# Three norm sums of each attention head, as two rounded-fp32 products each

## The chip, the cores and the metric

The kernel runs on one core of a Trainium2 chip. The metric is the device time of one execution in microseconds (us). One launch computes a whole layer of a hybrid trunk: 256 tokens of width 2048, one layer.

## The reference, cut to what matters

The layer is a mixer, a mixture of experts and a gated embedding. The change touches the mixer alone, in which eight heads are worked off one after the other. For each head there are three branches, and each needs norms of vectors over the head dimension of 128:

```
def rms_norm(x, gain, eps=1e-6):
    y = x * lax.rsqrt(jnp.mean(x * x, axis=-1, keepdims=True) + eps)
    return y * gain
def l2_norm(x, eps=1e-6):
    return x * lax.rsqrt(jnp.sum(x * x, axis=-1, keepdims=True) + eps)

# stick-breaking branch (sb):      q = rms_norm(q, q_gain) * d**-0.5 ; k = rms_norm(k, k_gain)
# gated delta net (dn):            q = l2_norm(q) * d**-0.5          ; k = l2_norm(k)
# sliding-window branch (sw):      q = rms_norm(q, q_gain)      (its two keys: once, before the heads)
```

After the three branches, a gated sum of their outputs goes through w_out. Then come the experts (all 32 have their weights streamed from HBM), and then the embedding gate.

## The kernel before

**Layout.** In the head stage channels lie on the 128 partitions and tokens along the free dimension. The head's q and k of the stick-breaking branch are the 512 columns of `raw_sb`, those of the delta net the first 512 columns of `cv` (after convolution and silu), the sliding-window q the 256 columns of `raw_sw`. A norm is a sum over partitions, so it is a matrix product of squares with a 128x128 matrix of ones: every partition of the result holds the sum. ScalarE squares, TensorE multiplies by `ones` into PSUM bank 5, ScalarE takes `(sum*scale + eps) ** -0.5` as Ln and Exp (`inverse_root`, two activations), and VectorE scales q and k with that. These are plain fp32 products; the profile shows each as two matmul instructions.

**Order of a head.** Each engine has its own program, a loop over heads 1 to 7 that calls `mix`, and a last `mix` for head 8 outside of the loop. While head n goes through its mixer, TensorE also computes the input projections of head n+1: eight tiles of 128 columns, each 16 rounded products of 512 columns (L570) and 16 of 256 (L573), cut into 32 pieces `dense(0)` to `dense(31)`. Those pieces stand between the small products in an order written out by hand. In the last head the pieces are those of the first gates (L748). A rounded product works on operands of type fp32r: `hi = round(x)`, written by ScalarE, and `lo = x - hi`, written by VectorE or GpSimd (L1397, L478), which also rounds as it is stored.

**The start of `mix` on each engine**, which is the place of the change:

TensorE does `dense(0)` to `dense(3)`, waits for `sb_sq`, does the first sum (L583), two transposes (L585), `dense(4)`, waits for `dn_sq` and for `sb_rt` (bank 5 has been read by then), does the second sum (L590), `dense(5)`, waits for `dn_rt` and `sw_sq`, does the third sum (L594), then `dense(6)`, `dense(7)` and the products with the normed q and k. A last sum of the head (L708) is the norm of the delta net's output.

ScalarE, all through the helper `f` (L1056), does three squares, loads the table that holds Exp and Ln (L1060), and then works the two roots `sb_rt` and `dn_rt`:

```
f(sq_sb, raw_sb[...], ACT.Square).then_inc(sem("sb_sq"), 1)      # wait: raw, 8n-2
f(sq_dn, cv[:, 0:2 * S], ACT.Square).then_inc(sem("dn_sq"), 1)   # wait: dn_silu
f(sq_sw, raw_sw, ACT.Square).then_inc(sem("sw_sq"), 1)           # wait: raw, 8n
load_exp_ln()
inverse_root(r_sb, bank[5][:], 1.0 / P).then_inc(sem("sb_rt"), 1)   # wait: sb_ss
inverse_root(r_dn, bank[5][:], 1.0).then_inc(sem("dn_rt"), 1)       # waits: head, dn_ss
```

VectorE copies two small things (L1496, L1497), waits for `sb_rt` and scales q and k (L1501, L1502), waits for `dn_rt` and scales the delta net's (L1505, L1506).

**Other places.** SyncE issues all DMAs; each weight load waits until TensorE is through with the slot (`tile_mm`, `unit_mm`, then `mused` for the experts). The temporaries `sq_*` and `r_*` are slices of the SBUF tensor `ring`, handed out by `tmp`; the profile names them all `ring`.

Of the kernel before, what the change touches and what calls it, by code (L numbers as in the profile page):

```python
# [16 lines left out]
F32R = mybir.dt.float32r  # L17
I32 = mybir.dt.int32
ALU = mybir.AluOpType
ACT = mybir.ActivationFunctionType  # L20
# [3 lines left out]
P = 128  # L24
D = 2048
KT = D // P
S = 256
# [55 lines left out]
def hybrid_trunk(nc, x, p, mix_norm, w_in, swa_q_norm, swa_k_norm, swa_sinks, sb_q_norm, sb_k_norm, dn_conv,  # L83
# [3 lines left out]
    with ctx:  # L87
        def sb(name, shape, dt=F32):
            return ctx.enter_context(nc.sbuf_tensor(name, shape, dt))
# [20 lines left out]
        def sem(name):  # L110
            name = base.get(name, (name, 0))[0]
            if name not in sems:
                sems[name] = ctx.enter_context(nc.semaphore(name))
            return sems[name]

        def event(name, n):

            name, before = base.get(name, (name, 0))
            return sem(name), n + before


        ring_at = -(-nc.sbuf_base // 32) * 32
# [5 lines left out]
        mo_at = -(-nc.sbuf_base // 32) * 32  # L128
# [9 lines left out]
        slot = [ring[:, 2048 * s:2048 * s + 2048].rearrange("p (t n) -> p t n", t=KT) for s in range(8)]  # L138
        arenas = [[ring, 16384, 24576], [mo, 0, 4096]]

        def tmp(n):
            for a in arenas:
                if a[1] + n <= a[2]:
                    a[1] += n
                    return a[0][:, a[1] - n:a[1]]
            raise MemoryError(n)

        cv, ex = tmp(768), tmp(768)
        sq_sb, r_sb, qk_sb, qk_dn, vt_sw, sq_dn, r_dn = (tmp(512) for _ in range(7))
        am, smx = tmp(384), tmp(384)  # L150
        r_sw = tmp(256)
        za, sp = tmp(384), tmp(384)
        sq_sw, q_sw, decT, attnT, vb = (tmp(256) for _ in range(5))
        pT = tmp(384)
        kbg, kdec, eG, nwT, state = (tmp(P) for _ in range(5))
        pm, n21 = (tmp(P).rearrange("p (t n) -> p t n", t=TT) for _ in range(2))
# [1 line left out]
        ez, v_sw, vn, raw_z, raw_sw, raw_v, v_sb = (tmp(256) for _ in range(7))  # L158
# [4 lines left out]
        vt_sw = vt_sw.rearrange("p (g n) -> p g n", g=2)  # L163
        raw_sb = sb("raw_sb", [P, 2, S])
# [7 lines left out]
        head = sb("head", [P, NF, NH])  # L172
# [10 lines left out]
        ident, ones, nones, negL, upper = (sb(n, [P, P]) for n in ("ident", "ones", "nones", "negL", "upper"))  # L183
        scan_masks = sb("scan_masks", [P, 4 * P])
        capdn, nmask, cumc, sufc = (scan_masks[:, P * i:P * i + P] for i in range(4))
        pin = scan_masks[:].rearrange("p (j n) -> p j n", j=2)
        capsb, masksw = sb("capsb", [P, 3, P]), sb("masksw", [P, 3, P])
        iota = sb("iota", [P, NSLOT + WIN])
        ioi = xnT[:, :, :].rearrange("p t s -> p (t s)")[:, 0:NSLOT + WIN].bitcast(I32)

# [18 lines left out]
        sw = tail[:, 512:768].rearrange("p (t s) -> p t s", t=TT)  # L209
# [40 lines left out]
        bank = [ctx.enter_context(nc.psum_tensor(f"bank{i}", [P, 512], F32)) for i in range(8)]  # L250
# [244 lines left out]
        def _(pe):  # L495
            mm = pe.matmul
# [45 lines left out]
            for k0 in range(0, KT, 4):  # L542
                for i, x_ in enumerate(x_parts):
                    for j in range(4):
                        m = mm(bank[7][32 * j:32 * j + 32, 0:S], abw[:, k0 + j, :], x_[:, k0 + j, :], start=(k0 + i == 0),
                               stop=(k0 == KT - 4 and i == 1))
# [8 lines left out]
            def wide(h, q, hold=None):  # L555


                s = q // 4
                p, to = s % PAIRS, bank[s % 2]
                if q % 4 == 0:  # L560
                    if not (isinstance(h, int) and 8 * h + s < 2):
                        pe.wait_ge(*event("raw", 8 * h + s - 1))
                    pe.wait_ge(*event("w_hi", 8 * h + s + PRO + 1))
                for i in range(*PIECES[q % 4]):
                    if i == KT:
                        pe.wait_ge(*(event("v_lo", 4 * h + s // 2 + 4) if s % 2 == 0 else event("w_lo", 4 * h + s // 2 + 2)))
                    if hold and i == PIECES[q % 4][1] - 1:
                        hold()
                    if i < KT:
                        m = mm(to[:].rearrange("p (a n) -> p a n", a=2), wh[p][:, i, :], xhl[:, :, i, :], start=(i == 0), stop=False,  # L570
                               skip_group_check=True)
                    else:
                        m = mm(to[:, 0:S], wl[p][:, i - KT, :], xh[:, i - KT, :], start=False, stop=(i == 2 * KT - 1),  # L573
                               skip_group_check=True)
                if q % 4 == 3:
                    m.then_inc(sem("tile_mm"), 1)

            def mix(m, n, dense):
# [1 line left out]
                for q in range(4):  # L580
                    dense(q)
                pe.wait_ge(*event("sb_sq", n))
                mm(bank[5][:], ones[:], sq_sb, start=True, stop=True).then_inc(sem("sb_ss"), 1)  # L583
                for t in range(TT):
                    m_ = pe.transpose(bank[2][:, t * P:t * P + P], raw_v[:, t * P:t * P + P], ident[:])  # L585
                m_.then_inc(sem("sb_vT"), 1)
                dense(4)
                pe.wait_ge(*event("dn_sq", n))
                pe.wait_ge(*event("sb_rt", n))
                mm(bank[5][:], ones[:], sq_dn, start=True, stop=True).then_inc(sem("dn_ss"), 1)  # L590
                dense(5)
                pe.wait_ge(*event("dn_rt", n))
                pe.wait_ge(*event("sw_sq", n))
                mm(bank[5][:, 0:S], ones[:], sq_sw, start=True, stop=True).then_inc(sem("sw_ss"), 1)  # L594
                dense(6)
                dense(7)

# [14 lines left out]
                for t in range(TT):  # L612
                    mm(bank[7][:, t * P:t * P + P], qk_dn[:, S + t * P:S + t * P + P], qk_dn[:, S + t * P:S + t * P + P],
                       start=True, stop=True)
# [28 lines left out]
                for r in range(6):  # L643
                    dense(13 + r, lambda: (pe.wait_ge(*event("dn_round", 6 * n - 5 + r)),
                                           pe.wait_ge(*event("dn_roundp", 6 * n - 5 + r))))
                    for t in range(TT):
# [4 lines left out]
                        for i, rows_ in enumerate(BLOCKS):  # L651
                            if r == 0:
                                m_ = mm(pow_psum[rows_, t, 0, :], pm[rows_, t, :], nT[rows_, t, CH * i:CH * i + CH],
                                        start=True, stop=True)
# [67 lines left out]
            for q in range(5, 32):  # L722
                wide(0, q)
                if q % 2 == 0 and q // 2 - 3 < 8:
                    i = q // 2 - 3
                    pe.wait_ge(*event("diag", i + 1))
                    if i >= 2:
                        pe.wait_ge(*event("diag_bc", i - 1))
                    mm(bank[4 + i % 2][:], ones[:], (cv if i % 2 == 0 else ex)[:, 0:512], start=True, stop=True)\
                        .then_inc(sem("diag_mm"), 1)  # L730
            with pe.Fori(1, NH) as h:
                mix(h - 1, h, lambda q, hold=None: wide(h, q, hold))

# [25 lines left out]
            def first_gates(q, hold=None):  # L759
# [8 lines left out]
                while at < end:  # L768
                    b = min(end, at // 24 * 24 + 24)
                    gate_unit(i, at // 24, at % 24, b - at // 24 * 24, hold if b == end else None)  # L770
                    at = b

            mix(NH - 1, NH, first_gates)

            def gate(i):
# [278 lines left out]
        def _(act):  # L1054
            def f(out, in_, func, **kw):
                return act.activation(out, in_, func, **kw)  # L1056

            def load_exp_ln():

                act.add_instruction(mybir.InstLoadActFuncSet(act_func_set_id=EXP_LN_SET, name=nc.get_next_instruction_name(),  # L1060
                                                             engine=mybir.EngineType.Activation))
# [17 lines left out]
            def hi(h, s):  # L1079

                p, before = s % PAIRS, 0 if isinstance(h, int) and h < 0 else 1 + 2 * h + s // PAIRS
                act.wait_ge(*event(f"full{p}", 16 * (before + 1)))
                f(wh[p][:], slot[p], ACT.Copy).then_inc(sem("w_hi"), 1)
# [16 lines left out]
            act.wait_ge(*event("tile_mm", 4))  # L1100
            f(sq_dn, bank[1][:], ACT.Copy).then_inc(sem("v_raw"), 1)
            hi(0, 0)
            act.wait_ge(*event("abT", 1))
            f(abT, bank[7][:, 0:S], ACT.Copy).then_inc(sem("abT_sb"), 1)
            act.wait_ge(*event("vT", 1))
# [21 lines left out]
            def mix(n, evac, hi, sigmoid_conv):  # L1127
                act.drain()
                act.wait_ge(*event("raw", 8 * n - 2))
                f(sq_sb, raw_sb[:, :, :].rearrange("p a s -> p (a s)"), ACT.Square).then_inc(sem("sb_sq"), 1)  # L1130
                act.wait_ge(*event("dn_silu", n))
                f(sq_dn, cv[:, 0:2 * S], ACT.Square).then_inc(sem("dn_sq"), 1)
                act.wait_ge(*event("raw", 8 * n))
                f(sq_sw, raw_sw, ACT.Square).then_inc(sem("sw_sq"), 1)
                load_exp_ln()
                act.wait_ge(*event("sb_ss", n))
                inverse_root(r_sb, bank[5][:], 1.0 / P).then_inc(sem("sb_rt"), 1)
                evac(0)
                act.wait_ge(*event("head", n))
                act.wait_ge(*event("dn_ss", n))  # L1140
                inverse_root(r_dn, bank[5][:], 1.0).then_inc(sem("dn_rt"), 1)
                hi(2)
# [86 lines left out]
            with act.Fori(1, NH) as h:  # L1229
                mix(h, lambda s: None, lambda s: hi(h, s), lambda: conv_sig(h + 1))  # L1230
# [24 lines left out]
            def o_hi(b):  # L1255
                f(oh[:, b, :, :], outs[:, b, :, :], ACT.Copy).then_inc(sem("o_hi"), 1)

            mix(NH, lambda s: o_hi(s - 4) if s in (4, 5) else None, unit_hi, lambda: sig(0))
            unit_hi(10)
            act.wait_ge(*event("head", NH + 1))  # L1260
# [99 lines left out]
        def _(dve):  # L1360
            tt, ts, stt = dve.tensor_tensor, dve.tensor_scalar, dve.scalar_tensor_tensor

            def nxt():

                dve.drain()  # L1365
# [127 lines left out]
            def mix(n, next_tap, next_silu, lo, evac):  # L1493
                one = ds(n - 1, 1)
                dve.drain()
                dve.tensor_copy(hs[:], head[:, 0:F_CONV, one].rearrange("p f a -> p (f a)"))  # L1496
                dve.tensor_copy(v_sw, vt_sw[:, ds((n - 1) // 4, 1), :].rearrange("p a s -> p (a s)"))  # L1497
                nxt()

                dve.wait_ge(*event("sb_rt", n))  # L1500
# [109 lines left out]
            with dve.Fori(1, NH) as h:  # L1610
                mix(h, lambda j: tap(j, h + 1), lambda: silu(h + 1), lambda s: lo(s % PAIRS, 8 * h + s + PRO) if s % 2 == 0 else None,
                    lambda s: add_halves(s, h))
# [293 lines left out]
```

## Time and profile before

| | us |
|---|---|
| median of 3 runs | 2091.62 (2090.89 to 2092.83) |
| the profiled execution | 2090.36 |
| its span, first to last instruction | 2088.6 |
| TensorE matmul busy | 1773.0 (85%) |
| VectorE / ScalarE / GpSimd busy | 899.3 / 684.9 / 194.7 |
| the eight heads | about 105 to 600 of the span |
| gates, branches, output projection | about 600 to 1050 |
| experts | about 1068 to 1990, the DMA engines full |

How to read it: the page gives each engine's busy time, the chain of waits that ended last (at each step to what released it), and groups of instructions by line and shape. PE is TensorE, PEld its weight loads, DVE VectorE, ACT ScalarE, POOL GpSimd, SPq SyncE's queue. In the timeline a row is: start us, duration us, engine, line, operation, output<-inputs, number of instructions in the row, and in square brackets the engine's idle time just before it and what ended it. A duration of several instructions reaches from the first one's start to the last one's end. Ln is a row that reads `bank,epsb`, the Exp after it one `ring<-ring`.

### The profile page before, as it was taken

To read this page: it belongs to the slowest core of one execution; us is meant where nothing else is said; L and a number is where in the kernel's file an instruction comes from. 1 tells how busy PE (TensorE), PEld (TensorE's weight loads), DVE (VectorE), ACT (ScalarE), POOL (GpSimd) and SP (SyncE) were. 2 spreads that over 40 slices of the span, in tenths; PEclk is the share of its full clock that TensorE was granted. 3 is DMA by queue.
4 is the path that set the end of the run, shared out by engine and by line. 5 is a ranking of instruction groups with operands and counts; after the bars stand their busy time and mean duration, and the time that the engine had idled before them with its cause. 6 is when DMAs were issued, how large, how long until landed. Compare 5 with 4: busy or idle time off the path is not lost.

```text
span 2088.6 us, 40207 instructions
## 1 busy us (share of the span) xinstructions
PE 1773.0 (85%) x16844; PEld 1273.9 (61%) x16845; DVE 899.3 (43%) x1457; ACT 684.9 (33%) x930; POOL 194.7 (9%) x168
## 2 busy tenths in 40 slices
PE   6999999999999999999977677767666666666698
PEld 6888888888788888888754333334333334333377
DVE  4666555666464544445443222223222222222274
ACT  4466665566663333433321110011010100010073
POOL 3433332322100000000000000000000000000000
PEclk9999999999999999999989888989899988898899
DMA  8645555445355555658769999999999999999972
GB/s 175 177 127 137 141 141 141 134 127 141 123 180 186 197 187 196 228 195 306 265 280 424 427 425 426 425 426 425 426 426 426 427 426 426 426 428 426 422 261 81
DMA packets 258923, 593.14 MB, mean 284 GB/s; under 512 B 31530, under 2 KB 171050, under 8 KB 225322
## 3 DMA queue, kind: packets, MB, share of 16 engines
q1 hardware_dynamic: 258858, 592.19, 76.0%
q8 instruction: 51, 0.84, 0.2%
q14 instruction: 14, 0.11, 0.0%
HBM read 590.07 MB, written 2.10 MB: 284 GB/s over the span
## 4 chain that ended last, share of the span: by engine, by line
PE 53%; DMA 37%; DVE 4%; SPq 2%; DVEq 1%; issue 1%; ACT 1%; ACTq 0%
DMA ring<-in_w_e_down 36%; PE bank L748 22%; PE bank L570 9%; PE bank L573 5%; PE bank L939 4%; PE bank L1002 4%; PE bank L912 1%; DVEq L1365 1%; SPq L306 1%; DMA mo<-in_w_ple_proj 1%; DVE wl L1397 1%; SPq L289 1%; ACT ring L1056 1%; PE bank L898 1%; DVE ring L1483 1%
## 5 line engine op out<-in xcount | busy, mean ns | idle before, releaser
L1056 ACT ACTIVATE wh<-ring 128x2048 fp32r<-128x2048 f32 x156 | 297.4, 1913 | 214.8 <-DMA ring<-in_w_in 103.1
L1616 DVE TENSOR_TENSOR wl<-ring,wh 128x2048 fp32r<-128x2048 f32 x86 | 197.0, 2291 | 211.4 <-ACT wh L1056 211.4
L1056 ACT ACTIVATE mo<-bank 64x128 f32<-64x128 f32 (+5 forms) x248 | 75.5, 308 | 642.0 <-PE bank L926 306.8
L570 PE MATMUL bank<-xhl,wh 128*128 128x512 f32 x1024 | 278.8, 411 | 1.0 <-ACT wh L1056 1.0
L912 PE MATMUL bank<-ring,mo 128*32 128x128 f32 x5120 | 178.5, 300 | 105.3 <-DMA ring<-in_w_e_up 84.1
L912 PEld LDWEIGHTS bank<-ring,mo 128*32 128x32 f32 x5120 | 155.7, 121 | 134.0 <-DMA ring<-in_w_e_up 99.8
L939 PE MATMUL bank<-ring,mo 128*32 128x512 f32 x1024 | 160.1, 755 | 81.4 <-DMA ring<-in_w_e_down 75.4
L570 PEld LDWEIGHTS bank<-xhl,wh 128*128 128x128 f32 x1024 | 183.8, 188 | 45.3 <-issue 10.1
L478 POOL TENSOR_TENSOR wl<-ring,wh 128x512 fp32r<-128x512 f32 x132 | 175.1, 1356 | 336.6 <-ACT wh L1056 336.6
L748 PE MATMUL bank<-wh,xhl 128*128 128x512 f32 x768 | 186.3, 392 | 0.4 <-DVE mo L1437 0.4
L748 PEld LDWEIGHTS bank<-wh,xhl 128*128 128x128 f32 x768 | 143.3, 188 | 31.0 <-issue 0.8
L1782 DVE TENSOR_TENSOR x_tok<-x_tok,bank 128x512 f32<-128x512 f32 x256 | 158.1, 679 | 0.0
L573 PE MATMUL bank<-xhl,wl 128*128 128x256 f32 x1024 | 141.8, 286 | 1.2 <-DVE wl L1397 0.5
L939 PEld LDWEIGHTS bank<-ring,mo 128*32 128x32 f32 x1024 | 32.8, 124 | 175.9 <-DMA ring<-in_w_e_down 90.1
L573 PEld LDWEIGHTS bank<-xhl,wl 128*128 128x128 f32 x1024 | 132.9, 190 | 11.3 <-DVE mo L1563 2.1
L1806 DVE TENSOR_TENSOR mo<-mo,bank 128x128 f32<-128x128 f32 x32 | 9.2, 287 | 266.4 <-PE bank L912 266.4
L1792 DVE COPY mo<-bank 128x512 f32<-128x512 f32 x32 | 22.1, 691 | 208.1 <-PE bank L898 208.1
L1056 ACT ACT_TABLE_LOAD x66 | 84.7, 1283 | 47.4 <-issue 41.9
L748 PE MATMUL bank<-wl,xhl 128*128 128x512 f32 x384 | 96.7, 391 | 0.0
L1056 ACT ACTIVATE raw_dn<-bank 128x512 f32<-128x512 f32 x32 | 19.1, 597 | 233.5 <-PE bank L939 233.5
L898 PE MATMUL bank<-hp,mo 128*32 128x512 f32 x512 | 74.9, 710 | 23.3 <-DVE mo L1789 16.0
L1397 DVE TENSOR_TENSOR wl<-ring,wh 128x2048 fp32r<-128x2048 f32 x36 | 87.5, 2433 | 3.9 <-ACT wh L1056 3.9
(357 smaller groups left out, 2192.1 us busy)
## 6 DMA issues: line engine op xcount, KB each, us to landing
ring<-in_w_e_down SPq DMA_DIRECT2D x64, 2048.0 KB, 26.3
ring<-in_w_in SPq DMA_DIRECT2D x116, 1024.0 KB, 5.5
ring<-in_w_e_up SPq DMA_DIRECT2D x48, 2048.0 KB, 26.4
ring<-in_w_e_gate SPq DMA_DIRECT2D x32, 2048.0 KB, 30.9
up_odd<-in_w_e_up SPq DMA_DIRECT2D x16, 2048.0 KB, 38.9
xnT<-in_w_e_gate SPq DMA_DIRECT2D x16, 2048.0 KB, 29.9
mo<-in_w_e_gate SPq DMA_DIRECT2D x16, 2048.0 KB, 34.3
ring<-in_w_out SPq DMA_DIRECT2D x16, 1024.0 KB, 5.2
```

The costliest lines, as they stand in the source:

```text
L478: i = pool.tensor_tensor(wl[p][:, k:k + 4, :], slot[p][:, k:k + 4, :], wh[p][:, k:k + 4, :], ALU.subtract)
L570: m = mm(to[:].rearrange("p (a n) -> p a n", a=2), wh[p][:, i, :], xhl[:, :, i, :], start=(i == 0), stop=False, skip_group_check=True)
L573: m = mm(to[:, 0:S], wl[p][:, i - KT, :], xh[:, i - KT, :], start=False, stop=(i == 2 * KT - 1), skip_group_check=True)
L748: m = mm(to[t][:], x_(k0 + k, t), w_[p][:, k, :], start=(first and j < 8 and k == 0), stop=(last and j >= 16 and k == 3))
L898: m = mm(bank[0][32 * j:32 * j + 32, :], selw[:, t, :], h_rows[:, t, 512 * j:512 * j + 512], start=(t == 0), stop=(t == 1))
L912: m = mm(bank[b][32 * j:32 * j + 32, 0:P], xw[:, 8 * (i % 2) + k, :], m_gu[piece][:, k, j * P:j * P + P], start=(i % 2 == 0 and k == 0), s ...
L939: m = mm(bank[3][32 * j:32 * j + 32, :], hT[:, 32 * c:32 * c + 32], m_down[i][:, 0, a, j * 512:j * 512 + 512], start=(c == 0), stop=(c == 3))
L1002: m = mm(bank[ACC_BANK[u // 2] + t][:], x_[:, 8 * (u % 2) + k, t * P:t * P + P], w_[:, k, :], start=(first and k == 0), stop=(last and k = ...
L1056: return act.activation(out, in_, func, **kw)
L1397: tt(wl[p][:], slot[p], wh[p][:], ALU.subtract).then_inc(sem("v_lo"), 1)
L1616: tt(ul[u % PAIRS], unit_slot[u % PAIRS], uh[u % PAIRS], ALU.subtract).then_inc(sem("u_lo"), 1)
L1782: i = tt(o, o, bank[4 + j][:], ALU.add)
```

## The change

The squares of the three norms are written twice by ScalarE: as fp32 (`sq_*`, as before) and rounded to fp32r (`*_hi`). VectorE takes the difference, `*_lo = sq - hi`, in place of `sq_*`. TensorE sums both parts with rounded ones, two fp32r products in place of one fp32 product. `sb_hi` lies in `r_sb`, `dn_hi` in `r_dn` and `sw_hi` in `r_sw`, which the roots overwrite afterwards; since `r_dn` is in use to the end of the head before, ScalarE's wait for `head` moves ahead of the second delta-net square. The keys' norm before the heads and the sum L708 stay as they are. Once, before the heads, ScalarE makes `ones_r`.

```diff
+        ones_r = sb("ones_r", [P, P], F32R)
+        sb_hi, sb_lo = rounded("sb_hi", "r_sb", 512), rounded("sb_lo", "sq_sb", 512)
+        dn_hi, dn_lo = rounded("dn_hi", "r_dn", 512), rounded("dn_lo", "sq_dn", 512)
+        sw_hi, sw_lo = rounded("sw_hi", "r_sw", 256), rounded("sw_lo", "sq_sw", 256)
...
 (TensorE, mix)
                 pe.wait_ge(*event("sb_sq", n))
-                mm(bank[5][:], ones[:], sq_sb, start=True, stop=True).then_inc(sem("sb_ss"), 1)
+                pe.wait_ge(*event("sb_sq_lo", n))
+                mm(bank[5][:], ones_r[:], sb_hi[:], start=True, stop=False)
+                mm(bank[5][:], ones_r[:], sb_lo[:], start=False, stop=True).then_inc(sem("sb_ss"), 1)
...
                 pe.wait_ge(*event("dn_sq", n))
+                pe.wait_ge(*event("dn_sq_lo", n))
                 pe.wait_ge(*event("sb_rt", n))
-                mm(bank[5][:], ones[:], sq_dn, start=True, stop=True).then_inc(sem("dn_ss"), 1)
+                mm(bank[5][:], ones_r[:], dn_hi[:], start=True, stop=False)
+                mm(bank[5][:], ones_r[:], dn_lo[:], start=False, stop=True).then_inc(sem("dn_ss"), 1)
                 dense(5)
                 pe.wait_ge(*event("dn_rt", n))
                 pe.wait_ge(*event("sw_sq", n))
-                mm(bank[5][:, 0:S], ones[:], sq_sw, start=True, stop=True).then_inc(sem("sw_ss"), 1)
+                pe.wait_ge(*event("sw_sq_lo", n))
+                mm(bank[5][:, 0:S], ones_r[:], sw_hi[:], start=True, stop=False)
+                mm(bank[5][:, 0:S], ones_r[:], sw_lo[:], start=False, stop=True).then_inc(sem("sw_ss"), 1)
...
 (ScalarE, before the heads: behind hi(0, 0), ahead of the abT copy)
+            act.wait_ge(*event("consts", 1))
+            f(ones_r[:], ones[:], ACT.Copy).then_inc(sem("ones_r"), 1)
...
 (ScalarE, mix)
-                f(sq_sb, raw_sb[:, :, :].rearrange("p a s -> p (a s)"), ACT.Square).then_inc(sem("sb_sq"), 1)
+                f(sq_sb, raw_sb[:, :, :].rearrange("p a s -> p (a s)"), ACT.Square)
+                f(sb_hi[:], raw_sb[:, :, :].rearrange("p a s -> p (a s)"), ACT.Square).then_inc(sem("sb_sq"), 1)
                 act.wait_ge(*event("dn_silu", n))
-                f(sq_dn, cv[:, 0:2 * S], ACT.Square).then_inc(sem("dn_sq"), 1)
+                f(sq_dn, cv[:, 0:2 * S], ACT.Square)
+                act.wait_ge(*event("head", n))
+                f(dn_hi[:], cv[:, 0:2 * S], ACT.Square).then_inc(sem("dn_sq"), 1)
                 act.wait_ge(*event("raw", 8 * n))
-                f(sq_sw, raw_sw, ACT.Square).then_inc(sem("sw_sq"), 1)
+                f(sq_sw, raw_sw, ACT.Square)
+                f(sw_hi[:], raw_sw, ACT.Square).then_inc(sem("sw_sq"), 1)
                 load_exp_ln()
...
-                act.wait_ge(*event("head", n))
                 act.wait_ge(*event("dn_ss", n))
...
 (VectorE, mix, behind the two copies)
+                for name, lo_, of, hi_ in (("sb", sb_lo, sq_sb, sb_hi), ("dn", dn_lo, sq_dn, dn_hi), ("sw", sw_lo, sq_sw, sw_hi)):
+                    dve.wait_ge(*event(f"{name}_sq", n))
+                    tt(lo_[:], of, hi_[:], ALU.subtract).then_inc(sem(f"{name}_sq_lo"), 1)
                 nxt()
 
                 dve.wait_ge(*event("sb_rt", n))
```

## Rows read from the trace of the kernel before

**Rows 1.** Windows: each engine's busy us (instructions), granted clock, DMA share, GB/s.

```profile
108.00:602.00 494.00, 490.91 (x3286) 400.04 (x3285) 289.74 (x542) 306.98 (x487) 149.09 (x115) 1.00 0.49 136
```

**Rows 2.** Chain of waits through head 4 (start us, us, what), part of it.

```profile
228.67 0.43 PE bank L708 x2
...
238.31 0.69 ACT ring L1056
```

**Rows 3.** Timeline, start of a loop head, all engines.

```profile
232.81 0.63 ACT L1056 ACTIVATE ring<-raw_sb 128x512 f32<-128x512 f32 x1
...
233.35 0.61 ACT L1056 ACTIVATE ring<-ring 128x512 f32<-128x512 f32 x1
233.87 0.40 ACT L1056 ACTIVATE ring<-mo 128x256 f32<-128x256 f32 x1
234.29 1.28 ACT L1060 ACT_TABLE_LOAD   x1
234.39 0.31 PEld L583 LDWEIGHTS bank<-ring,ones 128*128 128x128 f32 x2
...
235.58 0.69 ACT L1056 ACTIVATE ring<-bank,epsb 128x512 f32<-128x512 f32 x1
...
237.00 0.48 DVE L1501 SCALAR_TENSOR_TENSOR ring<-raw_sb,gains,ring 128x256 f32<-128x256 f32 x1 [3.84 <-ACT ring L1056]
237.09 0.30 PEld L590 LDWEIGHTS bank<-ring,ones 128*128 128x128 f32 x2 [0.39 <-issue]
237.12 1.10 PE L590 MATMUL bank<-ring,ones 128*128 128x512 f32 x2
...
239.75 0.30 PEld L594 LDWEIGHTS bank<-ring,ones 128*128 128x128 f32 x2 [0.58 <-ACT ring L1056]
...
294.55 0.63 ACT L1056 ACTIVATE ring<-raw_sb 128x512 f32<-128x512 f32 x1
```

**Rows 4.** Rounded products: two timeline rows, line L570 (min/median/max ns); a rounding copy; L583.

```profile
222.82 3.51 PEld L570 LDWEIGHTS bank<-xhl,wh 128*128 128x128 f32 x16
...
226.37 2.09 PEld L573 LDWEIGHTS bank<-xhl,wl 128*128 128x128 f32 x16
...
L570 PE MATMUL bank<-xhl,wh x1024: 387/393/800, 51.9 to 535.1; 128*128 128x512 f32 x171
...
242.52 1.91 ACT L1056 ACTIVATE wh<-ring 128x2048 fp32r<-128x2048 f32 x1
...
L583 PE MATMUL bank<-ring,ones x16: 590/591/592, 111.0 to 543.7; 128*128 128x512 f32 x16
```

**Rows 5.** Line L1442, VectorE on 128x512 SBUF operands (min/median/max ns).

```profile
L1442 DVE TENSOR_TENSOR ring<-ident,head x4: 680/927/1480, 61.8 to 83.2; 128x512 f32<-128x512 f32 x4
```

**Rows 6.** Timeline of the same loop head, further on.

```profile
248.73 0.56 DVE L1527 TENSOR_TENSOR ring<-bank,masksw 128x384 f32<-128x384 f32 x1 [0.80 <-PE bank L624]
```

**Rows 7.** Timeline, start of head 1.

```profile
105.49 7.21 POOL L478 TENSOR_TENSOR wl<-ring,wh 128x512 fp32r<-128x512 f32 x4 [12.12 <-ACT wh L1056]
...
110.03 0.28 DVE L1497 COPY mo<-ring 128x256 f32 x1
...
110.89 0.31 PEld L583 LDWEIGHTS bank<-ring,ones 128*128 128x128 f32 x2
...
112.07 0.69 ACT L1056 ACTIVATE ring<-bank,epsb 128x512 f32<-128x512 f32 x1 [2.46 <-PE bank L583]
```

**Rows 8.** Timeline, start of head 8.

```profile
544.36 0.69 ACT L1056 ACTIVATE ring<-bank,epsb 128x512 f32<-128x512 f32 x1 [1.38 <-PE bank L583]
```

**Rows 9.** Timeline before the heads.

```profile
53.35 0.51 PE L715 MATMUL bank<-ab_sel,ring 128*128 128x16 f32 x4
53.46 1.92 ACT L1056 ACTIVATE wh<-ring 128x2048 fp32r<-128x2048 f32 x1 [0.96 <-DMA ring<-in_w_in]
```

**Rows 10.** Routing stage: its window (columns as rows 1), its longest TensorE wait.

```profile
1049.00:1068.00 19.00, 9.29 (x53) 7.80 (x52) 11.21 (x50) 11.14 (x18) 0.78 (x2) 0.66 0.81 332
...
PE bank L866 <- DVE raw_dn L1733: 6.0, 1, 6.0
```

More of the change, by code:

```diff
@@ L139, in hybrid_trunk, with rounded, tmp @@
         arenas = [[ring, 16384, 24576], [mo, 0, 4096]]
-        def tmp(n):
-            for a in arenas:
+        places = {}
+        def rounded(name, of, n):
+            return nc.alloc_sbuf_tensor_at(name, [P, n], F32R, offset=places[of])
+        def tmp(n, name=None):
+            for a, at in zip(arenas, (ring_at, mo_at)):
                 if a[1] + n <= a[2]:
+                    places[name] = at + 4 * a[1]
                     a[1] += n
@@ L148, in hybrid_trunk @@
         cv, ex = tmp(768), tmp(768)
-        sq_sb, r_sb, qk_sb, qk_dn, vt_sw, sq_dn, r_dn = (tmp(512) for _ in range(7))
+        sq_sb, r_sb, qk_sb, qk_dn, vt_sw, sq_dn, r_dn = (tmp(512, n) for n in (
+            "sq_sb", "r_sb", "qk_sb", "qk_dn", "vt_sw", "sq_dn", "r_dn"))
         am, smx = tmp(384), tmp(384)
-        r_sw = tmp(256)
+        r_sw = tmp(256, "r_sw")
         za, sp = tmp(384), tmp(384)
-        sq_sw, q_sw, decT, attnT, vb = (tmp(256) for _ in range(5))
+        sq_sw, q_sw, decT, attnT, vb = (tmp(256, n) for n in ("sq_sw", "q_sw", "decT", "attnT", "vb"))
         pT = tmp(384)
@@ L730, in _ @@
                         .then_inc(sem("diag_mm"), 1)
+            pe.wait_ge(*event("ones_r", 1))
             with pe.Fori(1, NH) as h:
```

## The prediction

> **What bounds the kernel now.** I read the busy time and clock of the head stage first, then the chain of waits of one head, then the instructions in order of time at the head's start on all engines, then the same places in heads 1 and 8. From 108 to 602 us, where the eight mixes run, TensorE is busy 490.9 of 494 us at a granted clock of 1.00 (the 2.4 GHz level) [rows 1]. That says "TensorE's work is the bound", and a change that takes TensorE work away should gain. The chain says otherwise at one place in each head: between the deltanet norm sum (L590) and the sliding-window one (L594) it runs over ScalarE, Ln (0.69 us) and the Exp behind it [rows 2]. In order of time [rows 3] ScalarE does square, square, square, table load, Ln, Exp without a gap; Ln starts at 235.58, when the load has just ended, although the sum it reads was ready before; the next product's weights start at 237.09, when this Exp has ended (0.39 us idle), and L594 waits again (0.58) for the second Exp. So TensorE has only six dense products beside each root, and the pace from 234.4 to 239.75 is ScalarE's. The six loop heads 2 to 7 repeat these distances and both stalls to 0.02 us; the next one's first square starts at 294.55, a period of 61.74.
>
> **What the change takes off TensorE.** A rounded-fp32 product is issued every 0.22 us at 512 columns (16 weight loads in 3.51 us, the last alone 0.19: 3.32/15) and every 0.127 at 256 (1.90/15) [rows 4]. The fp32 product is two passes: L708's at 256 columns take 0.43 us of the chain [rows 2], so 0.86 at 512 columns. Two rounded products instead: 0.44 for 0.86 twice, 0.25 for 0.43 once: 1.0 us per head, 8 us in all. It counts only where TensorE sets the pace. Bounds of a new product: 0.222, and no saving at all (0.43, the fp32 pass).
>
> **What it adds to ScalarE.** Three more squares per head, all ahead of the table load. From start to start the present ones take 0.54, 0.52 and (256 columns, up to the load) 0.42 us; a second 256-column one directly behind a first takes 0.33 (0.54 less 256 x 0.83 ns; that rate is (1.91 - 0.63)/1536 from the 2048-column copy that writes fp32r [rows 4] and the square [rows 3], so the output type costs nothing extra). 0.54 + 0.52 + 0.33 = 1.39 us. Bounds: 1.28 x 0.83 = 1.06 by elements alone, 1.66 by the full durations (0.63 + 0.63 + 0.40). [...] The wait on "head" only moves forward on ScalarE, from before the second root to before the second deltanet square; "head" is given by VectorE's last operation of the head before, which stands on the same root as ScalarE's own way to the first square and is done before the deltanet square's turn: nothing.
>
> **What it adds to VectorE.** Three subtractions. A 128x512 operation of SBUF operands takes 0.68 us alone [rows 5]. In heads 2 to 7 they start when the squares are there (about 234.0, 235.1, 235.7) and end by 236.2; VectorE idles 3.8 us there until 237.00 [rows 3], and GpSimd's next piece needs ScalarE's copy of tile 3, behind all roots. Behind them in VectorE's queue stand the q and k scalings, which wait for the roots anyway: nothing. They do make the first product wait: its low part is ready at 234.0 + 0.7 = 234.7, so L583 starts 0.4 later than 234.39. That is covered: its sum is needed only when the table load ends. TensorE's three more waits are all fulfilled earlier than the ones beside them.
>
> **Heads 2 to 7, one by one step.** Table load ends and Ln starts 1.39 later (236.97), sb_rt 1.39 later (238.4). TensorE is through with dense piece 4 at 236.7 as before (L583 later by 0.4, its two products shorter by 0.42) and waits 1.8 us instead of 0.39. Then the deltanet product: before, 1.10 us from start to end of its two passes; now first start, 0.08 of start-up, 0.22 and one product's 0.39 [rows 4]: 0.69, that is 0.41 less (the start-up is the 0.08 by which 1.10 is over 0.43 and one pass's 0.59 [rows 4]). dn_rt comes 1.39 - 0.41 = 0.98 late, the stall of L594 stays, and there the cheaper product gives back 0.18: TensorE goes on 0.80 us late. Nothing takes that up later: the next slack is VectorE's 0.80 us wait for the sliding-window scores (L1527), which itself is released by TensorE [rows 6]; from there the chain runs VectorE, GpSimd's port, TensorE to the head's end, all started by that late event. At L708 the next head starts anew with the same distances, so 6 x 0.80 = +4.8 us. Bounds per head: 1.06 - 0.41 - 0.18 = +0.47, and 1.66 with no saving.
>
> **Head 1.** Here ScalarE had 2.46 us of slack ahead of Ln, so 1.39 is covered; but VectorE is late (L1497 ends 110.31) and GpSimd is subtracting weights until 112.7 [rows 7]. The four 128x512 products of L1442 in [rows 5] took 0.68 alone and up to 1.48 beside GpSimd's, 0.93 in the middle; I take 1.2. Low part ready about 111.8, L583 at 111.9 instead of 110.89, its sum about 0.64 later (1.0 less the shorter product), then -0.41 and -0.18: +0.05. If the subtraction is not hindered: -0.3. The Trainium skill (SBUF — State Buffer, "SBUF: two separate sides") has VectorE and GpSimd exclude each other for a whole instruction. By that a whole GpSimd piece would come first and head 1 would end near +0.7, which is inside the range.
>
> **Head 8.** The table load before the first square is absent and Ln waits 1.38 for L583 [rows 8]: 1.39 just fits. dn_rt comes 0.41 earlier, and from there ScalarE sets the pace: -0.4.
>
> **The rest.** The copy that makes the rounded ones (0.3 us, once) goes in front of the two abT copies; these end where ScalarE's wait of 0.96 us for a DMA begins (53.46 less 0.96), and what reads them is issued at 53.35 [rows 9]: nothing, or +0.3 without that cover. Behind the heads stand 450 us in which TensorE works as full as here; then the expert weights' stream starts, where the output projection ends (about 1049); weight loads are issued when TensorE has let a slot go, so the whole shift reaches the end. Sum: 4.8 + 0.05 - 0.4 = +4.4 us. Against the profiled execution (2090.36; span 2088.6 and 1.8 around it) that is 2094.8, span 2093.0; against the median of the three runs, 1.3 higher, 2091.62 + 4.4 = 2096.0.
>
> **Rivals.** (a) *TensorE sets the pace, faster.* If TensorE's issue time counted and the later roots were covered, all 1.0 us would be gained in each head: -8, 2083.6 us. For it: 99% busy. Against: both stalls in each loop head are ended by ScalarE. It decides only where ScalarE's added time is under 0.41 + 0.18 = 0.59 us a head; three instructions of 0.40 to 0.63 don't fit in that. 8%. (b) *The shift is taken up or the squares are cheap*: +0.47 a head or a part absorbed behind L594 (a slack like that of [rows 6] would have to be free of TensorE): 0 to +3; with 0.47 in each it is 2.8 - 0.35 = +2.5, 2094.1. 17%. (c) *Dearer*: the rounded products save nothing after a stall (their weights are loaded again for each), or waits for the low parts reach the path (VectorE 1.2 us later than forecast in heads 2 to 7 would do it): 1.4 to 1.7 a head, +8 to +10, about 2101. 10%. (d) *The clock falls* because TensorE waits 1.8 us and then about 0.4 where it waited 0.4 and 0.6. The trace has waits of 0.6 at clock 1.00; the router's stretch with a wait of 6.0 us had 0.66 [rows 10]. Should 5 us of matrix work in six heads run at 1.2 GHz it costs 2.5 us each, +15 more: 2111. 3%.
>
> **Numbers.** Forecast +3 to +6 (2094.6 to 2097.6): 62%. From no change a measurement tells about 0.2%, 4.2 us: below 2087.4 and above 2095.8. Faster: (a), 8%. Same: (b) and two fifths of the forecast's own case, 42%. Slower: the rest of it with (c) and (d), 50%. Range for 8 in 10: 2091.5 to 2099.5, that is (b) almost whole and the forecast with half of (c)'s way.
>
> **What would show it.** In a loop head six squares in a row and the table load near 235.7 of today's scale; TensorE's wait at L590 near 1.8 us and at L594 near 0.4; L590's two matmuls 0.6 to 0.7 us instead of 1.10; the loop heads' period (61.74 now) grown to 62.5; head 8 shorter. A period of 60.7 would show (a); a wait of L583 or L590 ended by VectorE would show (c). I am wrong if ScalarE's Ln does not start later, or if slack I took as tied to TensorE swallows the shift.

## The result, and the profile after

| | before | after |
|---|---|---|
| median of 20 runs, us | 2092.03 (2089.78 to 2093.89) | 2095.09 (2092.25 to 2100.09) |
| ratio, 95% interval | | 1.0017 [1.0011, 1.0023] |
| span of the profiled execution, us | 2088.6 | 2092.5 |
| TensorE / VectorE / ScalarE busy, us | 1773.0 / 899.3 / 684.9 | 1766.1 / 915.5 / 695.9 |

The change makes the kernel slower by 0.17%: 3.1 us between the medians, 3.6 by the ratio, 3.9 between the spans; +4.4 was forecast. TensorE is busy 7 us less and the kernel takes longer, so the first thing to look at is the start of a head. This is the timeline of a loop head after the change, from its first square (start us, us, engine, line, operation, tiles, count, and in brackets the idle time before):

```profile
233.96 0.63 ACT L1075 ACTIVATE ring<-raw_sb 128x512 f32<-128x512 f32 x1
234.49 0.61 ACT L1075 ACTIVATE sb_hi<-raw_sb 128x512 fp32r<-128x512 f32 x1
235.01 0.61 ACT L1075 ACTIVATE ring<-ring 128x512 f32<-128x512 f32 x1
235.14 0.69 DVE L1524 TENSOR_TENSOR sb_lo<-ring,sb_hi 128x512 fp32r<-128x512 f32 x1 [0.84 <-ACT sb_hi L1075]
235.53 0.62 ACT L1075 ACTIVATE dn_hi<-ring 128x512 fp32r<-128x512 f32 x1
235.94 0.19 PEld L596 LDWEIGHTS bank<-sb_hi,ones_r 128*128 128x128 f32 x1 [0.34 <-issue]
...
236.05 0.40 ACT L1075 ACTIVATE ring<-mo 128x256 f32<-128x256 f32 x1
...
236.36 0.40 ACT L1075 ACTIVATE sw_hi<-mo 128x256 fp32r<-128x256 f32 x1
...
236.78 1.28 ACT L1079 ACT_TABLE_LOAD   x1
...
238.07 0.69 ACT L1075 ACTIVATE ring<-bank,epsb 128x512 f32<-128x512 f32 x1
...
239.57 0.19 PEld L605 LDWEIGHTS bank<-dn_hi,ones_r 128*128 128x128 f32 x1 [1.71 <-issue]
239.60 0.47 PE L605 MATMUL bank<-dn_hi,ones_r 128*128 128x512 f32 x1 [1.31 <-ACT ring L1075]
...
240.35 0.69 ACT L1075 ACTIVATE ring<-bank,epsb 128x512 f32<-128x512 f32 x1 [0.89 <-PE bank L606]
...
241.78 0.19 PEld L611 LDWEIGHTS bank<-sw_hi,ones_r 128*128 128x128 f32 x1 [0.52 <-ACT ring L1075]
```

It answers to [rows 3]. Six squares stand where three stood; from the start of the first square to the start of the first Ln it is 4.11 us (238.07 - 233.96) where it was 2.77 (235.58 - 232.81). TensorE now idles 1.71 us ahead of the deltanet sum (L605) instead of 0.39, and 0.52 instead of 0.58 ahead of the third (L611). At L605 the row of the weight load names nothing that it waited for (`issue`); the row of the product behind it names ScalarE. The sum itself is quicker: from L605's weights to the second Ln 0.78 us, where it was 1.22 (238.31 - 237.09).

The chain of waits, which at this place ran over ScalarE only between L590 and L594, now runs over it from the last sum of the head before (L726) without a break up to L605:

```profile
229.81 0.45 PE bank L726 x2
230.28 0.48 ACT ring L1075
...
232.66 1.28 ACT L1075
233.96 0.63 ACT ring L1075
234.59 0.52 ACT sb_hi L1075
235.11 0.52 ACT ring L1075
235.63 0.52 ACT dn_hi L1075
236.15 0.31 ACT ring L1075
236.46 0.31 ACT sw_hi L1075
236.76 1.30 ACTq L1085
238.07 0.69 ACT ring L1075
```

The 1.28 us of L1075 at 232.66 are a table load, and the 1.30 of ACTq (ScalarE's queue) at 236.76 cover the one of L1079. Of the six squares the first stands on the chain with its whole 0.63 us, the others with 0.52 at 512 columns and 0.31 at 256.

The same window of the head stage shows TensorE busy 10 us less, at the same granted clock, 1.00 (columns as in [rows 1], which this row answers to). Not all of that is saved work: the heads end about 4 us later, so 18 fewer matmuls fall into the window (3268 for 3286):

```profile
108.00:602.00 494.00, 481.08 (x3268) 396.48 (x3267) 305.69 (x566) 316.26 (x509) 149.70 (x115) 1.00 0.49 135
```

And VectorE's wait for the sliding-window scores, [rows 6], is still ended by TensorE, 0.62 us instead of 0.80:

```profile
250.57 0.56 DVE L1554 TENSOR_TENSOR ring<-bank,masksw 128x384 f32<-128x384 f32 x1 [0.62 <-PE bank L642]
```

### The profile page after: what moved, and what is told of

Read it like the earlier page. It is cut to its first block, busy times and chain, and to the rows that moved or that the text cites. A ratio compares the mean times of both kernels' runs of the same rounds, so it can differ in the third digit from the quotient of the medians.

```text
span 2092.5 us, 40256 instructions
## 1 busy us (share of the span) xinstructions
PE 1766.1 (84%) x16844; PEld 1274.2 (61%) x16845; DVE 915.5 (44%) x1481; ACT 695.9 (33%) x955; POOL 195.0 (9%) x168
## 4 chain that ended last, share of the span: by engine, by line
PE 50%; DMA 37%; DVE 4%; ACT 3%; SPq 2%; issue 2%; DVEq 2%; ACTq 1%
DMA ring<-in_w_e_down 36%; PE bank L767 22%; PE bank L582 8%; PE bank L958 4%; PE bank L1021 4%; PE bank L585 4%; ACT ring L1075 2%; PE bank L931 1%; DVEq L1389 1%; SPq L318 1%; DVE wl L1421 1%; SPq L301 1%; DVE ring L1507 1%; PE bank L917 1%; ACTq L1149 0%
## 5 line engine op out<-in xcount | busy, mean ns | idle before, releaser
L1075 ACT ACTIVATE wh<-ring 128x2048 fp32r<-128x2048 f32 x156 | 297.4, 1913 | 213.7 <-DMA ring<-in_w_in 103.0
L1075 ACT ACTIVATE mo<-bank 64x128 f32<-64x128 f32 (+5 forms) x248 | 75.5, 307 | 636.6 <-PE bank L945 301.0
L585 PE MATMUL bank<-xhl,wl 128*128 128x256 f32 x1024 | 141.9, 287 | 1.1 <-DVE wl L1421 0.5
L585 PEld LDWEIGHTS bank<-xhl,wl 128*128 128x128 f32 x1024 | 133.0, 191 | 11.1 <-DVE mo L1590 2.0
L1075 ACT ACTIVATE raw_dn<-bank 128x512 f32<-128x512 f32 x32 | 19.1, 597 | 238.8 <-PE bank L958 238.8
```

## Where the time went, head by head

The weight loads of the head's last sum (L708, after: L726) are the same mark in every head. The distance from one mark to the next is called the period here; it is computed from their start times in each timeline:

| kernel | heads 2 to 7, each | head 8 | sum of heads 2 to 8 |
|---|---|---|---|
| before | 61.74 to 61.78 | 62.29 | 432.8 |
| after | 62.43 to 62.49 | 61.86 | 436.6 |

The means over heads 2 to 7 are 61.75 and 62.45: +0.70 us in each of the six heads (+4.2), and -0.43 in head 8. Head 1 adds 0.2: its mark comes 0.41 later (167.04 for 166.63), of which 0.23 were there before the head began. They go back to a DMA of weights that landed later: ScalarE's copy that waits for it starts at 50.11 instead of 49.83, ahead of anything the change adds, and in the runs below the same copy starts between 48.86 and 50.11, so this part is not counted as the change's. The copy that makes the rounded ones was covered, as forecast: at 53.72 (53.46 before) ScalarE still waits 0.74 us for a DMA. At the end of the output projection the shift is 4.3 us (SyncE's L341 at 1049.10, after at 1053.37), at the end of the span 3.9. So the stages behind the heads hand it through.

## Experiments

"Period" is the distance of the marks above in heads 2 to 7, with the difference of the means behind it. The first edit is shown against the kernel before; the others against the changed kernel, the last one against the kernel that its expectation names. The second median of each run is that of the kernel before, timed beside it.

### ScalarE's part alone

```diff
 (ScalarE, mix: the first of the three pairs of squares)
-                f(sq_sb, raw_sb[:, :, :].rearrange("p a s -> p (a s)"), ACT.Square).then_inc(sem("sb_sq"), 1)
+                f(sq_sb, raw_sb[:, :, :].rearrange("p a s -> p (a s)"), ACT.Square)
+                f(sb_hi[:], raw_sb[:, :, :].rearrange("p a s -> p (a s)"), ACT.Square).then_inc(sem("sb_sq"), 1)
...
```

The sums on TensorE stay fp32 products of `sq_*`, and VectorE subtracts nothing.

> The kernel before with only ScalarE's part of the change: six squares a head instead of three, the rounded ones unused; fp32 products, no subtraction, no new wait. My theory (ScalarE's chain sets the pace from the squares to the second root in heads 2 to 7): the whole 1.34 us of the added squares in each loop head, period 63.08 instead of 61.74, nothing in head 1 (2.46 us of slack before its Ln) and nothing in head 8 (1.38): +8.0 us, ratio about 1.0038. Rival A (TensorE's issue time sets the pace, ScalarE's squares are covered): 0, period 61.74. Rival B (what the change costs comes from VectorE's subtractions and the waits on them): 0 as well.

Measured: 2098.34 against 2091.63, ratio 1.0035 [1.0023, 1.0047]; period 63.02 to 63.05, that is +1.28; head 8 62.24 (before 62.29). Three squares that nothing reads cost 6.7 us; 8.0 were expected, and by the marks heads 2 to 8 take 7.7 more (440.45 for 432.80). Both rivals said 0. The squares turn into a longer stall of TensorE ahead of the second sum:

```profile
235.90 1.28 ACT L1073 ACT_TABLE_LOAD   x1
237.19 0.69 ACT L1069 ACTIVATE ring<-bank,epsb 128x512 f32<-128x512 f32 x1
237.95 0.63 ACT L1069 ACTIVATE ring<-ring 128x512 f32<-128x512 f32 x1
238.69 0.30 PEld L602 LDWEIGHTS bank<-ring,ones 128*128 128x128 f32 x2 [1.73 <-issue]
```

It is 1.73 us where the kernel before has 0.39 [rows 3]: 1.34 more, of which the third sum's stall gives 0.06 back (0.52 for 0.58).

### TensorE's part alone

```diff
-                f(sq_sb, raw_sb[...], ACT.Square)
                 f(sb_hi[:], raw_sb[...], ACT.Square).then_inc(sem("sb_sq"), 1)
...
                 mm(bank[5][:], ones_r[:], sb_hi[:], start=True, stop=False)
-                mm(bank[5][:], ones_r[:], sb_lo[:], start=False, stop=True)
+                mm(bank[5][:], ones_r[:], sb_hi[:], start=False, stop=True)
...
```

The other two sums are changed in the same way, without waits for low parts.

> Only TensorE's part: ScalarE writes three squares, all rounded; each sum is two rounded products of the same rounded squares; no subtraction and no wait on one. It leaves out the remainders (and doubles the sums). My theory: only what is shorter in latency after a wait counts: 0.44 at L590's place and 0.19 at L594's, 0.63 in each of heads 1 to 7 (period 61.11), 0.43 in head 8: -4.8 us, ratio 0.9977. Rival A: the full issue time of the three products, 1.0 us in each head, period 60.7: -8 us, ratio 0.9962.

Measured: 2085.69 against 2091.63, ratio 0.9969 [0.9957, 0.9981]; period 61.12 to 61.16, that is -0.61; head 8 61.50, -0.79. The 0.63 of the loop heads holds, the 1.0 of the issue time does not. In heads 1 and 8 the gain was larger than I said: there ScalarE, with three squares only, has slack ahead of the first root too, so that root also comes earlier by the shorter sum. Head 8 gains 0.4 more than expected for it, and so does head 1 (from the start of the dense weights ahead of the norm sums to those behind them it takes 7.46 us where the kernel before takes 8.49). The two waits of a loop head:

```profile
235.21 0.19 PEld L603 LDWEIGHTS bank<-dn_hi,ones_r 128*128 128x128 f32 x1 [0.78 <-issue]
...
235.98 0.69 ACT L1072 ACTIVATE ring<-bank,epsb 128x512 f32<-128x512 f32 x1 [0.89 <-PE bank L604]
...
237.42 0.19 PEld L608 LDWEIGHTS bank<-sw_hi,ones_r 128*128 128x128 f32 x1 [0.54 <-ACT ring L1072]
```

The first wait doubles from 0.39 to 0.78: the 0.42 us that the first sum no longer takes TensorE are waited out. The two period changes, +1.28 and -0.61, add up to +0.67; the change has +0.70.

### Without the subtractions

```diff
                 pe.wait_ge(*event("sb_sq", n))
-                pe.wait_ge(*event("sb_sq_lo", n))
                 mm(bank[5][:], ones_r[:], sb_hi[:], start=True, stop=False)
-                mm(bank[5][:], ones_r[:], sb_lo[:], start=False, stop=True)
+                mm(bank[5][:], ones_r[:], sb_hi[:], start=False, stop=True)
...
 (VectorE)
-                    tt(lo_[:], of, hi_[:], ALU.subtract).then_inc(sem(f"{name}_sq_lo"), 1)
```

> The changed kernel without VectorE's subtractions and TensorE's three waits on them: six squares, each sum two rounded products of the rounded squares. It leaves out the remainders. My theory: the loop heads keep the changed kernel's period of 62.44, since ScalarE sets the pace and the subtractions are covered; only head 1, where the subtraction of 1.77 us beside GpSimd holds L596 up, is 0.8 us shorter than in the changed kernel. In all +2.7 us on the kernel before, ratio 1.0013. Rival B (the subtractions cost it): period back at 61.74 or lower, no more than the kernel before.

Measured: 2094.74 against 2091.63, ratio 1.0013 [1.0004, 1.0022]; period 62.44 to 62.48, the changed kernel's; head 8 61.88. In head 1, from the start of the dense weights (L585) ahead of the norm sums to those behind them: 109.03 to 116.46, 7.43 us, against 109.22 to 117.90 in the changed kernel, 8.68. So the subtractions cost nothing in heads 2 to 8 and 1.25 us in head 1 (0.8 expected), where the changed kernel shows the two long ones at 1.77 and 1.76 us beside GpSimd:

```profile
105.72 7.64 POOL L490 TENSOR_TENSOR wl<-ring,wh 128x512 fp32r<-128x512 f32 x4 [12.12 <-ACT wh L1075]
...
110.26 0.28 DVE L1521 COPY mo<-ring 128x256 f32 x1
110.46 1.77 DVE L1524 TENSOR_TENSOR sb_lo<-ring,sb_hi 128x512 fp32r<-128x512 f32 x1
112.15 1.76 DVE L1524 TENSOR_TENSOR dn_lo<-ring,dn_hi 128x512 fp32r<-128x512 f32 x1
112.34 0.19 PEld L596 LDWEIGHTS bank<-sb_hi,ones_r 128*128 128x128 f32 x1 [1.16 <-issue]
```

The runs themselves can't tell 1.25 us (the interval is 3.8 us wide); the traces do.

### The third branch's squares moved into a gap

```diff
-                act.wait_ge(*event("raw", 8 * n))
-                f(sq_sw, raw_sw, ACT.Square)
-                f(sw_hi[:], raw_sw, ACT.Square).then_inc(sem("sw_sq"), 1)
                 load_exp_ln()
                 act.wait_ge(*event("sb_ss", n))
                 inverse_root(r_sb, bank[5][:], 1.0 / P).then_inc(sem("sb_rt"), 1)
                 evac(0)
+                act.wait_ge(*event("raw", 8 * n))
+                f(sq_sw, raw_sw, ACT.Square)
+                f(sw_hi[:], raw_sw, ACT.Square).then_inc(sem("sw_sq"), 1)
                 act.wait_ge(*event("dn_ss", n))
...
```

> The changed kernel with the two 256-column squares of the sliding-window branch moved from ahead of the table load to between the two roots, where ScalarE idles 0.89 us for L606; VectorE's subtraction of them moves behind L1529. The same computation. My theory: 0.73 us (0.31 + 0.42) leave the path and fit in the gap, period 62.44 - 0.73 = 61.71, so -4.4 us on the changed kernel, about level with the kernel before (-0.3 us, ratio 0.9999). If the order of the squares does not matter (rival A or B): period stays 62.44, ratio 1.0017.

Measured: 2091.74 against 2091.63, ratio 1.0000 [0.9991, 1.0009]; period 61.84 to 61.87, that is 0.60 less than the changed kernel and 0.10 more than the kernel before. The same six squares, the same products: only where two of the squares stand differs (with their subtraction, which moved behind them). The miss of 0.13 a head is one of my sum: a 256-column square takes 0.31 from start to start, and the 0.11 more ahead of the table load stay there whichever square is the last, so taking both away frees 0.62 and not 0.73. In the gap, 0.89 us wide in the changed kernel, they leave 0.27:

```profile
238.16 0.40 ACT L1075 ACTIVATE ring<-mo 128x256 f32<-128x256 f32 x1
...
238.47 0.40 ACT L1075 ACTIVATE sw_hi<-mo 128x256 fp32r<-128x256 f32 x1
...
239.14 0.69 ACT L1075 ACTIVATE ring<-bank,epsb 128x512 f32<-128x512 f32 x1 [0.27 <-PE bank L606]
```

### The table load moved out of the chain

```diff
                 f(sw_hi[:], raw_sw, ACT.Square).then_inc(sem("sw_sq"), 1)
-                load_exp_ln()
...
                     if r == 4:
                         f(ez, raw_z, ACT.Sigmoid).then_inc(sem("z_sig"), 1)
                         sigmoid_conv()
+                        load_exp_ln()
...
+            load_exp_ln()
             with act.Fori(1, NH) as h:
```

> The changed kernel with the load of the Exp and Ln table moved from behind the squares to behind the two sigmoids of the head before (and once ahead of the loop); with it the loads before the head's last Ln, before its Exp and before the first square go as well, so none stands between L726 and the second root. The same computation. My theory: the squares start about 2.6 us earlier, Ln then waits for L597 and not for ScalarE; L605 no longer stalls, L611 still does by 0.4 us. Period 62.44 - 1.9 = 60.5 in heads 2 to 7, head 8 0.25 shorter, head 1 the same: -11.7 us on the changed kernel, -8.6 on the kernel before, ratio 0.9959. If ScalarE's chain does not set the pace, nothing moves: 1.0017.

Measured: 2084.79 against 2092.66, ratio 0.9967 [0.9954, 0.9980]; period 60.71 to 60.74, that is -1.02; head 8 61.50. The gain on the kernel before is 7.9 us by the medians, 8.6 were expected. This version beats both kernels. All four loads between the sigmoids and the first root (ahead of Ln, of Exp, of the first square and of the first root's Ln) have become one that stands off the chain (behind the sigmoids, at 207.39), and ScalarE waits for TensorE at the first root:

```profile
228.00 0.47 ACT L1075 ACTIVATE ring<-bank,epsb 128x256 f32<-128x256 f32 x1 [3.76 <-PE bank L726]
228.54 0.42 ACT L1075 ACTIVATE ring<-ring 128x256 f32<-128x256 f32 x1
...
229.12 0.63 ACT L1075 ACTIVATE ring<-raw_sb 128x512 f32<-128x512 f32 x1 [0.16 <-issue]
...
233.25 0.19 PEld L596 LDWEIGHTS bank<-sb_hi,ones_r 128*128 128x128 f32 x1
...
234.03 0.69 ACT L1075 ACTIVATE ring<-bank,epsb 128x512 f32<-128x512 f32 x1 [2.10 <-PE bank L597]
...
235.53 0.19 PEld L605 LDWEIGHTS bank<-dn_hi,ones_r 128*128 128x128 f32 x1 [0.37 <-issue]
...
237.75 0.19 PEld L611 LDWEIGHTS bank<-sw_hi,ones_r 128*128 128x128 f32 x1 [0.52 <-ACT ring L1075]
```

I had expected 60.5, with no stall at L605; it is there, 0.37, because a sum, Ln and Exp (2.28 us, 233.25 to 235.53) are longer than the work that TensorE has meanwhile. In the kernel before, the distances from the first sum to the second and on to the third were 2.70 us (234.39 to 237.09) and 2.66 (to 239.75). Now they are 2.28 and 2.22. With the 0.19 at the third sum that makes 1.05 less, and the period is 1.02 lower. This is also about the 1.0 us of issue time of rival (a), but TensorE does not set the pace here: it still waits 0.37 and 0.52 us, about as long as before (0.39 and 0.58).

### The same move without the change

> The kernel before with the same move of the table load and nothing of the change. My theory: there the first Ln starts at 235.58 both because the load ends then and because L583's fp32 sum is only ready at 235.5, so the move alone gives nothing at the first root: period 61.74 less at most 0.1, 0 to -0.6 us, ratio 0.9997 to 1.0. Rival: the load alone is the brake and the rounded products have no part in it: then it gains as much here as in the changed kernel, -1.9 a head, -11 us.

Measured: 2092.21 against 2092.66, ratio 1.0000 [0.9992, 1.0009]; period 61.72 to 61.75, no gain. Here ScalarE waits as well, but the fp32 sum is not ready earlier than the load used to end:

```profile
234.59 0.31 PEld L583 LDWEIGHTS bank<-ring,ones 128*128 128x128 f32 x2
...
235.76 0.69 ACT L1056 ACTIVATE ring<-bank,epsb 128x512 f32<-128x512 f32 x1 [3.84 <-PE bank L583]
...
237.26 0.30 PEld L590 LDWEIGHTS bank<-ring,ones 128*128 128x128 f32 x2 [0.37 <-issue]
```

From 234.59 to 237.26 it is 2.67 us, before 2.70. Neither the early load alone (-0.02) nor the change alone (+0.70) gains; together they give -1.02. In the kernel before, the table load ends at 235.57 and the fp32 sum at 235.53 [rows 3]: the early load takes away the one and the shorter sum the other, and they end at the same time.

### Filling the two waits that remain

```diff
-                for i in range(*PIECES[q % 4]):
+                a, b = (8 * (q - 4), 8 * (q - 3)) if 4 <= q < 8 else PIECES[q % 4]
+                for i in range(a, b):
...
```

`PIECES` is (0, 6), (6, 12), (12, 20), (20, 32).

> The kernel with the changed norm sums and the early table load, and the projection tile whose pieces stand between the norm sums cut into four pieces of 8 products instead of 6, 6, 8 and 12. The same computation. There TensorE still waits 0.37 us at L605 and 0.52 at L611 for ScalarE in each loop head while its start-to-start distances L596 to L605 to L611 are set by latencies. My theory: two more products (0.44 us) before each of the two waits are free, and 0.8 us of work leaves the stretch behind L611: period 60.73 - 0.8 = 59.9 in heads 2 to 7, head 1 alike, head 8 unchanged: -5.6 us on the kernel with the early load, ratio to the kernel before about 0.994. Rival: behind L611 ScalarE and VectorE set the pace (their copies and the softplus), so TensorE's earlier arrival turns into a wait before L554's product and the period stays at 60.7.

> The kernel before with only the other cut of that tile (8, 8, 8, 8). Its two waits are 0.39 and 0.58 us. My theory: 0.39 and 0.44 of work move into them, period 61.74 - 0.8 = 60.9, seven heads: -5.6 us, ratio 0.9973. Rival as above: 61.7 and 1.0.

Measured: on the early-load version 2084.86 against 2092.85, ratio 0.9961 [0.9948, 0.9975], period 60.58 to 60.60, 0.14 lower instead of 0.8; on the kernel before 2090.66 against 2092.85, ratio 0.9989 [0.9980, 0.9998], period 61.41 to 61.43, 0.33 lower. Both waits are gone, but my theory held for less than half of the 0.8 and the rival for the rest. In the view of what TensorE's weight loads waited for, in one head of the version on the kernel before (us in total, times, longest), no wait at the norm sums is left and the one for VectorE's softmax has grown to 0.7 (0.40 before, at L640):

```profile
PEld bank L641 <- DVE ring L1556: 0.7, 1, 0.7
```

In the early-load version it is 0.9 (0.4 without the new pieces). VectorE's wait for TensorE ahead of the softmax, 0.80 us in [rows 6], is gone; the operation (now L1528) starts without idle time behind VectorE's own chain of scalings, a subtraction of weights, softplus and the tile's sum:

```profile
247.15 0.68 DVE L1438 TENSOR_REDUCE raw_dn<-bank 128x256 f32<-128x512 f32 x1
...
247.76 0.56 DVE L1528 TENSOR_TENSOR ring<-bank,masksw 128x384 f32<-128x384 f32 x1
```

That wait was the most by which TensorE could come earlier there without VectorE's chain coming earlier too. And from that operation to L641 it takes 0.34 us longer than before (5.58 for 5.24), for which one operation accounts:

```profile
249.09 0.56 DVE L1533 TENSOR_SCALAR sm<-sm,hs 128x2 f32<-128x2 f32 x1
```

In the kernel before, it takes 0.23 us (L1532, at 250.05). GpSimd's last subtraction of weights ends at 249.63 in the new version and at 249.74 in the kernel before. So it was over before L1532 began, and now L1533 starts while it runs and ends right behind it. In the early-load version the same operation takes 0.59 and ends 0.02 us behind GpSimd's. The gain of 0.33 is thus smaller than the two waits together because VectorE sets the pace from there on and meets GpSimd on the way.

Between 0.9961 and 0.9967, taken on different chips, the runs show no difference; by the marks the new pieces are worth 0.14 us a head there.

## Why the prediction was right

**The mechanism.** That the pace from the squares to the third sum is ScalarE's, and that the change lengthens ScalarE's way by more than it shortens TensorE's sums, was right, and the two halves measured alone are +1.28 and -0.61 us a head. The prediction says that ScalarE ends both stalls of a loop head; the row of L590 names only `issue`, so for the first stall that was inferred from the Exp that ends just before, and the experiment with the squares alone shows it: the stall grows by the squares. Rival (a), faster by the issue time, said -8 us; TensorE's part alone, without any cost, gives -5.9 by the medians, and by the marks -4.4 in heads 2 to 8 (428.35 for 432.80) and 1.0 in head 1.

**What the change adds to ScalarE.** Forecast 1.39, measured 1.34 (4.11 - 2.77), and the rounded output costs nothing: squares into fp32r and fp32 are both 0.52 apart. The forecast was too high in the second 256-column square (0.31, not 0.33) and in the added 512-column squares, which it took at 0.54 and 0.52; only the first interval of a head is that long (0.53 to 0.54), and both added ones cost 0.52.

**The shorter sum.** Forecast -0.41 at L590 and -0.18 at L594; measured -0.44 (1.22 to 0.78) and -0.19 (from L594's weights to those of the tile's low part 1.23 us, after 1.04). 1.34 - 0.44 - 0.19 = 0.71, where 0.80 was forecast and the period grew by 0.70. This difference of 0.1 a head, six times, is the miss (0.6; head 1 gives 0.15 back); the sum over the heads is 4.0 instead of 4.4.

**VectorE.** Forecast as covered in heads 2 to 7, low part ready 0.4 after TensorE wanted it (measured: L596 idles 0.34): right, and the experiment without the subtractions has the same period.

**Head 1.** Forecast +0.05, measured +0.2. The subtraction was taken at 1.2 us beside GpSimd and was 1.77. That the result is so close is partly luck: the prediction has the low part ready at 111.8, while its own terms (110.31 + 1.2) give 111.5, and with that head 1 would have come out at about -0.25. Measured it was ready at 112.23, that is 112.0 without the 0.23 us that the head began later. The Trainium skill's rule (SBUF — State Buffer, "SBUF: two separate sides"), by which the loser waits for a whole instruction, was put at up to +0.7 for the head and was the better guide for the single instruction. The trace agrees: GpSimd's third subtraction of weights ends at 111.68 and `sb_lo` 0.55 us behind it, the fourth ends at 113.36 and `dn_lo` again 0.55 us behind it.

**Head 8.** Forecast -0.4, measured -0.43: the added squares just fitted into the 1.38 us of slack.

**Hand-through.** Forecast as complete: 4.3 us at the end of the output projection. It was the right answer for a delay. For a gain it would have been wrong: the last pair of experiments shows that TensorE can't come more than some 0.8 us earlier at the scores before VectorE sets the pace, a bound that stood in [rows 6] and was read in one direction only. It holds where TensorE alone comes earlier; with the early table load the roots come earlier and VectorE's chain with them, and the wait of 0.62 us stays.

**The chances.** Half was given to slower by over 0.2%. The interval of the result, 0.11% to 0.23%, lies mostly below that line. The 3.1 us lie at the lower end of the +3 to +6 that had 62%.

## What to carry to other kernels

An engine that is 99% busy is not the bound at the places where a row says that it waited for another. Price a change by what it does to the waits between the two engines, start to start, and by the busy time only where no wait stands. Here 1.0 us less work in a head was worth 0.6 us, and three cheap instructions on the other engine, put ahead of a table load, took 1.3. When two things end at the same time (a table load and a sum), removing either one alone shows no gain; try both together before dropping one. And look for the nearest gap of the engine that you load before you add to the front of its chain.

## What the runs showed that I had not expected

The place of the Exp and Ln table load that is written by hand decides how many loads the profile shows. Where it stood behind the squares, a head had five table loads of 1.28 us: before the sigmoids, Ln, Exp and the first square, and the placed one. With it behind the sigmoids there are two, in both kernels. Nothing stands any more between the last root's Ln and Exp (228.00 to 228.54), where the changed kernel has a load from 230.81 to 232.09.

A subtraction of two SBUF operands, 128x512, took 0.69 us in a loop head and in head 8, and 1.77 and 1.76 in head 1, where GpSimd was subtracting too. That is 2.6 times, and more than the 1.48 us at most in [rows 5]. The two engines took turns, a whole instruction each, and GpSimd paid as well: its last two subtractions there took 3.09 us together (2.65 in the kernel before).
